# Latent queries of the sample row: 12 products over head pairs with a block-diagonal stationary tile, in place of 48 small ones

### What is the reference?

```python
DEC_SEQ, PAST_LEN, N_HEADS, QK_NOPE, QK_ROPE, KV_LORA = 16, 512, 8, 64, 32, 256

def sample_attention(q_nope, q_rope, c_all, kr_all, w_kv_b, q_pos):
    L = c_all.shape[1]
    w = w_kv_b.reshape(KV_LORA, N_HEADS, QK_NOPE + V_DIM)
    w_uk, w_uv = w[..., :QK_NOPE], w[..., QK_NOPE:]
    q_lat = jnp.einsum('bqhn,lhn->bqhl', q_nope, w_uk)      # the latent queries
    s = (jnp.einsum('bqhl,bkl->bhqk', q_lat, c_all)
         + jnp.einsum('bqhr,bkr->bhqk', q_rope, kr_all)).astype(jnp.float32) * ATTN_SCALE
    ...
    p = jax.nn.softmax(s, axis=-1).astype(c_all.dtype)
    o_lat = jnp.einsum('bhqk,bkl->bqhl', p, c_all)
    return jnp.einsum('bqhl,lhv->bqhv', o_lat, w_uv)
```

### What does the change do?

The two weight pieces of 64 rows and four heads become one piece, uk, of 128 rows: an even head's weights on partitions 0 to 63, the odd head's on 64 to 127, four pairs, brought by two transfers. The queries are written into a zeroed tile q_wide of 640 columns so that, for pair a, the window of 128 columns from 128a holds head 2a on the upper 64 rows and head 2a+1 on the lower 64 rows, each in its own 16 columns, and zeros elsewhere. This window is the stationary tile; the pair's weights (128 x 256) are streamed. The four pairs add up in one PSUM region with (head, token) on the partitions. ScalarE copies it out, and in T9 TensorE turns it with two transpositions into the layout that the scores need; its split in high and low moves one step later. GpSimd zeroes q_wide once in T0. The splitting plan follows, with two entries set by hand for T9 and T10.

```diff
-STREAM1 = (... "T0 T1 T2 T3 wq0 T4 T5 wq1 T6 T7 T8 uk0 uk1 wp T9 T10 ckvt krope "
+STREAM1 = (... "T0 T1 T2 T3 wq0 T4 T5 wq1 T6 T7 T8 uk wp T9 T10 ckvt krope "
...
-SPLIT_BY_HAND = {..., "T4": "wq1", "T6": "T8", "T8": "T9"}
+SPLIT_BY_HAND = {..., "T4": "wq1", "T6": "T8", "T8": "T9",
+                 "T9": "krope", "T10": "T12"}
...
-        W |= {name: ring(name, (NOPE, 4, LORA)) for name in ("uk0", "uk1")}
+        W["uk"] = ring("uk", (P, 4, LORA))
...
+        def of_pairs(t, odd):
+            return t[odd * NOPE:(odd + 1) * NOPE, :].rearrange("p (a c) -> p a c", a=4)[:, :, odd * NEW:(odd + 1) * NEW]
...
         (on_sp; "uk": g["w_uk"].rearrange("p (a o) n -> o p a n", o=2))
-                sp.dma_start(staged(n), src[name]).then_inc(landed[n % RAWS], 16)
+                if name == "uk":
+                    for odd in range(2):
+                        sp.dma_start(staged(n)[odd * NOPE:(odd + 1) * NOPE], src[name][odd]).then_inc(landed[n % RAWS], 16)
+                else:
+                    sp.dma_start(staged(n), src[name]).then_inc(landed[n % RAWS], 16)
...
         (on_pool)
+                if name == "T0":
+                    pool.wait_ge(n_done, 1)
+                    if lows[0]:
+                        pool.wait_ge(low_p, lows[0])
+                    for t in q_wide:
+                        pool.memset(f32(t), 0.0).then_inc(zeroed, 1)
+                    pool.wait_ge(zeroed, 2)
...
         (on_act)
                 if before == "T8":
+                    act.wait_ge(lat_done, 1)
+                    act.activation(lat[:, :], ps_lat[:, 0:LORA], ACT.Copy).then_inc(lat_kept, 1)
+                if before == "T9":
                     act.wait_ge(lat_done, 2)
-                    act.activation(ql_hi, ps_lat[:, 0:2 * P].rearrange("p (a t) -> p a t", t=P), ACT.Copy).then_inc(row_high, 1)
+                    act.activation(ql_hi, ps_lat[:, 2 * P:4 * P].rearrange("p (a t) -> p a t", t=P), ACT.Copy).then_inc(row_high, 1)
...
                 if before == "T6":
                     act.wait_ge(q_high, HEADS)
-                    act.activation(qs_hi[:, :, :], q_s[0:NOPE, :, :], ACT.Copy).then_inc(qs_high, 1)
+                    act.wait_ge(zeroed, 2)
+                    for odd in range(2):
+                        op = act.activation(of_pairs(q_wide[0], odd), q_s[0:NOPE, odd::2, :], ACT.Copy)
+                    op.then_inc(qs_high, 1)
...
         (on_dve)
-                    dve.tensor_tensor(qs_lo[:, :, :], q_s[0:NOPE, :, :], f32(qs_hi[:, :, :]), ALU.subtract).then_inc(qs_low, 1)
+                    for odd in range(2):
+                        op = dve.tensor_tensor(of_pairs(q_wide[1], odd), q_s[0:NOPE, odd::2, :], f32(of_pairs(q_wide[0], odd)), ALU.subtract)
+                    op.then_inc(qs_low, 1)
...
-                if before == "T8":
+                if before == "T9":
                     dve.wait_ge(row_high, 2)
-                    dve.tensor_tensor(ql_lo, ps_lat[:, 0:2 * P].rearrange("p (a t) -> p a t", t=P), f32(ql_hi), ALU.subtract)\
+                    dve.tensor_tensor(ql_lo, ps_lat[:, 2 * P:4 * P].rearrange("p (a t) -> p a t", t=P), f32(ql_hi), ALU.subtract)\
                        .then_inc(row_low, 1)
...
         (on_pe)
-            def latent_queries(part):
-                wait_low(pe, f"uk{part}")
+            def latent_queries():
+                wait_low(pe, "uk")
                 pe.wait_ge(qs_low, 1)
-                for hh in range(4):
-                    h = 4 * part + hh
-                    for lt in range(2):
-                        mm = product(pe, ps_lat[:, lt * P + h * NEW:lt * P + (h + 1) * NEW],
-                                     [t[:, hh, lt * P:(lt + 1) * P] for t in W[f"uk{part}"]],
-                                     (qs_hi[:, h, :], qs_lo[:, h, :]), h == 0 and lt == 0, False)
+                for a in range(4):
+                    mm = product(pe, ps_lat[:, 0:LORA], [t[:, a * P:(a + 1) * P] for t in q_wide], [t[:, a, :] for t in W["uk"]],
+                                 a == 0, a == 3)
+                mm.then_inc(lat_done, 1)
+
+            def latents_turned():
+                pe.wait_ge(lat_kept, 1)
+                for lt in range(2):
+                    mm = pe.transpose(ps_lat[:, (2 + lt) * P:(3 + lt) * P], lat[:, lt * P:(lt + 1) * P], keep.ident[:, :])
                 mm.then_inc(lat_done, 1)
...
                 if name == "T8":
-                    latent_queries(0)
-                    latent_queries(1)
+                    latent_queries()
+                if name == "T9":
+                    latents_turned()
```

More of the change, by code:

```diff
@@ L101 @@
 STEP = {name: i for i, name in enumerate(STEPS)}
-STREAM1 = ("x0 q0 x1 x2 q1 u3 u2 u1 u0 kv0 kv1 kv2 T0 T1 T2 T3 wq0 T4 T5 wq1 T6 T7 T8 uk0 uk1 wp T9 T10 ckvt krope "
+STREAM1 = ("x0 q0 x1 x2 q1 u3 u2 u1 u0 kv0 kv1 kv2 T0 T1 T2 T3 wq0 T4 T5 wq1 T6 T7 T8 uk wp T9 T10 ckvt krope "
            "T11 T12 T13 T14 ckv T15 uv wv wk").split()
@@ L112 @@
 TAKEN = {name: STEP[name] for name in STREAM1 if name in STEP} | {
-    "x0": 0, "x1": 0, "x2": 0, "kv0": STEP["new"], "kv1": STEP["new"], "kv2": STEP["new"], "wq0": STEP["T4"], "wq1": STEP["T6"], "uk0": STEP["T8"],
-    "uk1": STEP["T8"], "wp": STEP["T9"], "ckvt": STEP["T10"], "krope": STEP["T10"], "ckv": STEP["T14"],
+    "x0": 0, "x1": 0, "x2": 0, "kv0": STEP["new"], "kv1": STEP["new"], "kv2": STEP["new"], "wq0": STEP["T4"], "wq1": STEP["T6"], "uk": STEP["T8"], "wp": STEP["T9"], "ckvt": STEP["T10"], "krope": STEP["T10"], "ckv": STEP["T14"],
     "uv": STEP["end0"], "wv": STEP["end0"], "wk": STEP["end0"]}
-SPLIT_BY_HAND = {"q0": "u3", "q1": "u2", "u3": "u1", "u2": "kv0", "u1": "kv2", "u0": "T1", "new": "T2", "T4": "wq1", "T6": "T8", "T8": "T9"}
+SPLIT_BY_HAND = {"q0": "u3", "q1": "u2", "u3": "u1", "u2": "kv0", "u1": "kv2", "u0": "T1", "new": "T2", "T4": "wq1", "T6": "T8", "T8": "T9",
+                 "T9": "krope", "T10": "T12"}
 TRIGS = 4
@@ L175, in tokens @@
         nv_hi, nv_lo = keep.nv_room
-        qs_hi, qs_lo = pair("qs", [NOPE, HEADS, NEW])
+        q_wide = keep.wide_room
+        lat = sb("lat", [P, LORA])
         rq = sb("rq", [ROPE, HEADS, NEW])
@@ L206, in tokens @@
         rq_copied, qs_high, qs_low = sem("rq_copied"), sem("qs_high"), sem("qs_low")
+        lat_kept, zeroed = sem("lat_kept"), sem("zeroed")
         lat_done, scored, soft, expd, p_turned = sem("lat_done"), sem("scored"), sem("soft"), sem("expd"), sem("p_turned")
@@ L218, in wait_taken @@
             else:
-                eng.wait_ge(*{"wq0": (head_done, 4), "wq1": (head_done, 8), "uk0": (lat_done, 1), "uk1": (lat_done, 2),
+                eng.wait_ge(*{"wq0": (head_done, 4), "wq1": (head_done, 8), "uk": (lat_done, 1),
                               "wp": (pooled, 4), "ckvt": (scored, 1), "ckv": (l_done, 1)}[name])
@@ L238, in staged, with landings @@
             return raw[0:rows, n % RAWS, 0:a * m].rearrange("p (a m) -> p a m", a=a)
+        def landings(n):
+            return sum(32 if STREAM1[m] == "uk" else 16 for m in range(n % RAWS, n + 1, RAWS))
+        def of_pairs(t, odd):
+            return t[odd * NOPE:(odd + 1) * NOPE, :].rearrange("p (a c) -> p a c", a=4)[:, :, odd * NEW:(odd + 1) * NEW]
         def wait_low(eng, name):
@@ L256, in on_sp @@
         def on_sp(sp):
-            src = {"wq0": g["w_q"][:, 0:4, :], "wq1": g["w_q"][:, 4:8, :], "uk0": g["w_uk"][:, 0:4, :],
-                   "uk1": g["w_uk"][:, 4:8, :], "ckvt": g["ckv_t"], "krope": g["krope_t"],
+            src = {"wq0": g["w_q"][:, 0:4, :], "wq1": g["w_q"][:, 4:8, :], "uk": g["w_uk"].rearrange("p (a o) n -> o p a n", o=2),
+                   "ckvt": g["ckv_t"], "krope": g["krope_t"],
                    "wp": g["w_pool"], "ckv": g["ckv"], "uv": g["w_uv"], "wv": g["w_v"], "wk": g["w_k"]}
@@ L336, in split @@
                 name = STREAM1[n]
-                act.wait_ge(landed[n % RAWS], 16 * (n // RAWS + 1))
+                act.wait_ge(landed[n % RAWS], landings(n))
                 if name in RINGED and RINGED.index(name) >= RING:
@@ L1885, in build @@
             keep.pt_room = [keys[:, 2 * SEQ + i * 4 * P:2 * SEQ + (i + 1) * 4 * P].rearrange("p (a t) -> p a t", a=4) for i in range(2)]
+            keep.wide_room = [keys[:, 2 * SEQ + i * 640:2 * SEQ + (i + 1) * 640] for i in range(2)]
             keep.nv_room = [keys[0:ROPE, i * LORA:(i + 1) * LORA] for i in range(2)]
```

### What did one profiled run look like?

How to read it: one execution, slowest core, us unless ns; L and a number is a source line. 1 busy time by engine, 2 the same in 40 slices (tenths; PEclk the granted TensorE clock), 3 DMA queues, 4 the chain that set the end, 5 groups by cost and what they waited for, 6 DMA issues and landing times.

```text
span 630.6 us, 12699 instructions; the slowest of 8 cores (623.5 to 630.6 us)
## 1 busy us (share of the span) xinstructions
PE 577.7 (92%) x3911; PEld 547.6 (87%) x3911; DVE 402.6 (64%) x763; ACT 338.7 (54%) x673; POOL 276.1 (44%) x224
## 2 busy tenths in 40 slices
PE   3999789999999999999989499999999999999980
PEld 3999779997788888889979499999999999999970
DVE  3699985767658475682258878776787778331315
ACT  4556645656486666766145844655655556343302
POOL 0310420011043535465248796656555565655713
PEclk9889987799989999995688788888888888888895
DMA  7685334400000000213224156454445545544102
GB/s 225 181 241 145 64 120 150 131 29 0 2 1 1 2 2 2 113 51 139 68 59 143 33 168 201 134 168 152 151 145 161 163 141 182 200 165 138 52 2 73
DMA packets 23669, 67.74 MB, mean 107 GB/s; under 512 B 6706, under 2 KB 8587, under 8 KB 23467
## 3 DMA queue, kind: packets, MB, share of 16 engines
q1 hardware_dynamic: 23284, 66.63, 33.7%
q10 hardware_dynamic: 320, 0.30, 0.2%
HBM read 65.30 MB, written 1.61 MB: 106 GB/s over the span
## 4 chain that ended last, share of the span: by engine, by line
PE 80%; DVE 8%; issue 5%; ACT 3%; POOL 1%; DMA 1%; DVEq 0%; ACTq 0%; SPq 0%; POOLq 0%
PE tk_b L89 5%; PE at_m L89 5%; PE at_m L90 5%; PE at_m L91 5%; PE at_s L89 5%; PE at_s L90 5%; PE at_s L91 5%; PE tk_b L90 5%; PE tk_b L91 5%; PE at_k L89 4%; PE at_k L90 4%; PE at_k L91 4%; PE at_o L89 3%; PE at_o L91 3%; PE at_o L90 3%
## 5 line engine op out<-in xcount | busy, mean ns | idle before, releaser
L1460 POOL TENSOR_TENSOR ff_w_lo<-ff_raw,ff_w_hi 128x1024 fp32r<-128x1024 f32 (+1 forms) x50 | 130.8, 2620 | 51.0 <-ACT ff_w_hi L1539 47.5
L1539 ACT ACTIVATE ff_w_hi<-ff_raw 128x1024 fp32r<-128x1024 f32 (+1 forms) x78 | 87.2, 1119 | 28.8 <-PE at_m L91 11.3
L971 POOL TENSOR_TENSOR at_p_lo<-at_p,at_p_hi 128x264 fp32r<-128x264 f32 x64 | 57.7, 906 | 82.8 <-ACT at_p_hi L1025 79.8
L89 PE MATMUL tk_b<-keys_keys,tk_ring_hi 128*128 128x288 f32 (+2 forms) x184 | 60.6, 329 | 10.5 <-DVE tk_ring_lo L490 9.9
L90 PE MATMUL tk_b<-keys_keys,tk_ring_lo 128*128 128x288 f32 (+2 forms) x184 | 59.3, 322 | 0.0
L91 PE MATMUL tk_b<-keys_keys,tk_ring_hi 128*128 128x288 f32 (+2 forms) x184 | 59.1, 321 | 0.0
L1060 DVE TENSOR_REDUCE at_nm<-at_m 100x1 f32<-100x512 f32 (+1 forms) x64 | 42.6, 687 | 12.5 <-PE at_m L1159 11.4
L89 PE MATMUL at_s<-ff_x_hi,ff_w_hi 128*128 128x280 f32 x136 | 43.3, 319 | 7.1 <-POOL ff_x_lo L1517 7.1
L89 PEld LDWEIGHTS tk_b<-keys_keys,tk_ring_hi 128*128 128x128 f32 x184 | 39.0, 212 | 12.0 <-issue 11.5
L90 PE MATMUL at_m<-ff_x_hi,ff_w_lo 128*128 128x280 f32 x144 | 45.0, 313 | 0.0
L91 PE MATMUL at_m<-ff_x_lo,ff_w_hi 128*128 128x280 f32 x144 | 45.0, 313 | 0.0
(11 more groups left out here) (406 smaller groups left out, 1988.5 us busy)
## 6 DMA issues: line engine op xcount, KB each, us to landing
ff_raw<-in_w_up SPq DMA_DIRECT2D x44, 512.0 KB, 3.8
ff_raw<-in_w_down SPq DMA_DIRECT2D x16, 704.0 KB, 4.6
tk_raw<-in_x_all SPq DMA_DIRECT2D x16, 512.0 KB, 4.2
ff_raw<-in_w_o SPq DMA_DIRECT2D x8, 512.0 KB, 4.4
ff_raw<-in_w_pg SPq DMA_DIRECT2D x8, 512.0 KB, 3.7
tk_raw<-in_w_qu SPq DMA_DIRECT2D x6, 512.0 KB, 5.3
ff_res<-in_x_res SPq DMA_DIRECT2D x1, 1120.0 KB, 5.0
out_y<-ff_r SPq DMA_DIRECT2D x8, 140.0 KB, 2.0
```

Of the source, the lines that this page charges most:

```text
L89: pe.matmul(out, lh, rh, start=first, stop=False, skip_group_check=True)
L971: pool.tensor_tensor(p_lo[:, i % H_RING, 0:w], p[:, i % P_RING, 0:w], f32(p_hi[:, i % H_RING, 0:w]), ALU.subtract).then_inc(low, 1)
L1460: pool.tensor_tensor(w_lo[n % RAWS_F][:, 0:width(n)], raw[n % RAWS_F][:, 0:width(n)], f32(w_hi[n % RAWS_F][:, 0:width(n)]), ALU.subtract). ...
L1539: act.activation(w_hi[n % RAWS_F][:, 0:width(n)], raw[n % RAWS_F][:, 0:width(n)], ACT.Copy).then_inc(whi, 1)
```

### How long did it take before?

| what | value |
|---|---|
| time, median of 3 runs | 638.32 us (629.8 to 640.64) |
| profiled execution, its own time | 632.22 us |
| span of the profiled core (core 5, the slowest) | 630.6 us |
| spans of all cores | 623.5 to 630.6 us |
| granted TensorE clock, mean of a core | 0.860 to 0.880 |
| busy share of the span: PE, PEld, DVE, ACT, POOL | 92%, 87%, 64%, 54%, 44% |
| chain that ended last: PE, DVE, issue, ACT | 80%, 8%, 5%, 3% |
| `tokens` | from 0 to about 141 us |

### Faster or slower?

Run time went down by 1.4%.

The changed kernel takes 627.02 us (median; 622.77 to 642.07) beside 637.69 us for the kernel before on the same chip; the ratio is 0.9861, with a 95% interval of 0.9814 to 0.9908, so it is 0.9 to 1.9% faster (1.4% is some 8.9 us). In some executions of either kernel the cores of one half of the chip are granted a lower clock and end later; the ratio leaves those out, so it is not the quotient of the two medians, which lie 10.7 us apart. The profiled execution took 626.57 us, its slowest core (core 1) 625.0 us.

What follows compares the result with a forecast made beforehand. The chain that ended last was taken as 80% TensorE, latent queries included. Products (6.3 to 7.7 us) and clock (5.2 to 2.6 us) give 9 to 10 us, minus 2: 638.3 - 7.5 = 631, set at 630, range 621 to 638 us.

Steps and rivals of the forecast that it cites:

- the three terms behind it: Latent queries and what follows: products save 6.3 to 7.7 us, full clock turns 5.2 us into 2.6, waits return 2 us.
- The first term, the products: Latent queries in T8: 12 products over 256 columns replace 48, with two transpositions added, taking 6.3 to 7.7 us from TensorE.
- The step that failed: the clock: T8 onward: more likely than not, dense products hold TensorE's clock, which had been granted at half (0.50) through 102.2 us.
- What the clock gave: Behind the latent queries: with the clock held, the following 5.2 us become 2.6 us.
- The give-back: T9 and following tiles: TensorE meets VectorE's late low halves and other engines' slack shrinks, so 2 us are returned.
- The strongest case against: T9 to T12: TensorE meets VectorE, waits cool its clock for another 5 us, uk transfers land late; time near 642 us.

### Why was the prediction right in size and wrong on the clock?

The forecast was 630 us, 8.3 us less than the 638.3 us before, from a net saving of 7 to 8 us. The kernel took 627.02 us beside 637.69 us (0.9 to 1.9% faster, some 8.9 us), and the stretch in question, from the first latent query to the first keys of attention, became 8.6 us shorter. The size was right; of the three terms behind it only the first was, and the errors of the two others cancelled.

**The main cause.** Twelve products took the place of 48 on the chain of TensorE. With the 48 small products put back into the changed kernel, with all else left but what takes up their result, that stretch was 54.56 us; with the 12 wide ones it is 45.15 us, and in the kernel before it was 53.71 us. The change's other parts (one weight piece in place of two, less work for VectorE, another plan of splits) gain nothing measurable.

**Two halves.** When the 12 wide products were done four times over, 48 products again, the stretch was 49.52 us. So 36 products fewer are worth 49.52 - 45.15 = 4.4 us (3.7 us by the 45.84 us that the changed kernel had on a second chip), and 36 times the 0.118 us of one at full clock is 4.2 us. The other 54.56 - 49.52 = 5.0 us is what 48 narrow products cost more than 48 wide ones, though they stream a sixteenth of the columns; most of it is the clock. On core 0 the mean granted clock between 84 and 104 us was 0.66 with narrow and 0.91 with wide products, and 0.25 of 20 us is 5.0 us of full clock lost; on that core the stretches differ by 6.0 us (56.33 and 50.30). (0.50 is the 1.2 GHz level, 1.00 the 2.4 GHz level.)

**The first term, the products, held.** The forecast costed a wide product at 0.12 us from a 288-column product in the old trace. It came out at 0.118 us, and the step at 1.89 us where 1.4 to 2.8 was said; from 9.28 us this takes away 7.4 us, or 7.1 with the two transpositions (0.14 us apart), inside the forecast 6.3 to 7.7. The small products stood 0.11 us apart at full clock and 0.21 us at half, with 16 columns on 64 rows, with 16 columns on 128 rows and with 32 columns on 128 rows. Wide ones of 256 columns at half clock stood 0.21 us apart as well. Each of these has a stationary tile of 128 columns; where the kernel before has 16 columns behind a stationary tile of 64 columns, they stand 0.06 us apart (core 0, full clock; 128*64 is the stationary tile):

```profile
139.66 0.20 PE L91 MATMUL tk_b<-keep_mixh,tk_ring_hi 128*64 128x16 f32 x1
139.72 0.20 PE L89 MATMUL tk_b<-keep_mixh,tk_ring_hi 128*64 128x16 f32 x1
```

So up to some 256 columns a product is priced by the columns of its stationary tile. The Trainium skill (TensorE: Matmul & The Clock Gate, section LDWEIGHTS) says that loading a stationary tile goes by its 128 columns and not by its rows; the equal steps of 9.28 us with 64 rows and 9.25 us with 128 rows agree.

**The step that failed: the clock.** The prediction held it more likely than not that dense products keep the clock at full. They did not: it fell on six of eight cores about where it had before, for some 3.4 us (from 90.0 us on core 0) in place of 10 to 14 us (13.6 us on core 5 of the kernel before). One ground for it was that TensorE had waited repeatedly between 70 and 80 us and kept its clock. That was read from core 5 (1.00 throughout); on core 3 of the same execution the mean was 0.79 from 76 to 84 us. What made the clock fall in T8 is the wait of 1.8 to 2.8 us ahead of the latent queries. With that wait filled by 24 dense products, no core of the changed kernel had a low clock between 84 and 104 us. What kept it down before were the narrow products: in the kernel before with its wait filled in the same way, the clock was full for the first 3 us of the small products on core 0 (5 us on core 7) and then fell all the same, with TensorE busy 5.40 of 5.40 us, so the narrow products need no wait ahead of them to lower it. The Trainium skill (TensorE: Matmul & The Clock Gate, Part 1, The HAM clock gate) has a monitor set the clock by how busy the engine has been recently. The fall after the wait agrees; in the stretch of narrow products the profile's busy share was 100% and the clock fell, so that share does not tell it.

**What the clock gave.** Behind the latent queries 2.6 us were to be won by the clock, in T9 and the pooling. From the pooling product to the scores it was 11.3 us before and 10.1 us after, 1.2 us less, two transpositions included. TensorE meets VectorE there: T9 began 3.58 us after the first latent query on core 1, where the clock was full, and 3.58 us on core 0, where it was low; to the scores it was 11.9 us on the two cores with a full clock and 12.0 to 12.3 us on the six others. So the short low stretch costs at most 0.4 us here. With the wait filled the distance to the keys had the same median (49.16 us in both, counted from the last product ahead of the wait, on other chips), but it ranged from 46.6 to 49.7 us, and on seven of the eight cores the clock fell between 104 and 120 us instead (mean 0.89). What a clock that is full throughout would be worth is therefore open; the one core that kept it was there after 46.56 us.

**The give-back.** 2 us were set aside for waits. The waits came, but took nothing by the keys: from the scores to the keys it was 33.11 us before and 33.14 us after. One wait was where it was forecast (1.0 us ahead of T9, on cores 1 and 7). The larger one was not foreseen: TensorE waits 2.2 us (median of the cores) for a normalised token tile where it waited 0.5 us. The chain behind it starts with TensorE's own scores and goes over the row's Exp, a split, a reload of ScalarE's table (1.28 us) and a square root. From the scores until TensorE goes on behind it takes 13.0 to 13.9 us before and 13.3 to 13.7 us after, so being 8.6 us ahead does not lengthen the wait; a higher clock does, since TensorE then has its other work done sooner. With the 48 small products back in place the two cores with a full clock there waited 2.4 us, as long as such cores do with the wide ones, and the six others (mean 0.86) 1.0 us. In the kernel before, cores at 0.93 waited 1.5 us, 0.9 us less than 2.4, and the plan of splits fits it: ScalarE now makes a split of 2.00 us between the Exp and the reload, where it made one of 1.06 us. Neither the plan nor the reload was changed by itself.

**The sum.** 7.4 us came from the step of the latent queries, 1.2 us from there to the scores and nothing behind them: 8.6 us. The forecast had up to 7.7 us, then 2.6 us for the clock and 2 us back. The clock gave less than half of its term and the give-back nearly nothing, so that the total came out right was in part luck.

**The strongest case against** (colder clock, VectorE's new order, late transfers, 642 us) did not come: the wait ahead of T9 is 1.0 us on two cores, the later one takes nothing by the keys, and the clock was higher, not lower, in T9.

**Where the saving stays.** The stage of output projection and feed-forward began 8.6 us and its last product started 8.9 us earlier than before (medians over the cores). In the profiled executions the slowest core's span fell by 5.6 us only, from 630.6 to 625.0 us, since core 1 ended 3.5 us behind the next (the other seven lie between 618.2 and 621.5 us). On a second chip the same kernel gained 0.8%, with an interval up to no gain.

### What carries over to other kernels?

Count products by their stationary tiles, not by the columns streamed: where fewer than some 256 columns follow each tile (0.118 us with 256, 0.11 us with 16), let the small operand stand, block-diagonal over zeros if need be, and stream the large one. Small products cost twice when they are many in a row, once in their own time and again in the clock of what follows them. And before paying for the rest of the clock, see which engine TensorE would meet, and look at where the clock falls next: here filling a wait brought the clock back for 20 us, it fell behind them on seven of eight cores, and no gain could be told. A wait that has grown is no loss by itself; measure from the event that starts its chain to where the engine goes on.

### What did the runs show of the hardware that was not expected?

- Narrow products lower the granted clock with TensorE busy throughout: after 24 dense products and with no wait, 16-column products ran at full clock for 3 us and then at half; the clock stayed low until about 103 us (core 0).
- 48 products of 256 columns (49.52 us to the keys) are faster in sum than 48 of 16 columns (54.56 us), with sixteen times the columns.
- With 24 products of 32 columns the step took 3.29 us, 2.8 times less than with 48 of 16 columns (9.25 us): half the number, and on core 4 most of it at full clock. The clock stayed low behind them (0.57 from 90 to 96 us on core 4).
